# Recurrence gates one job earlier, blocks 3 and 4 around one pair of table loads, and ScalarE evacuating the last half features

## The chip, the cores and the metric

The program runs on all 8 cores of one Trainium2 chip, each core with its own share of the tokens and no exchange between cores. The metric is the device time of the slowest core in microseconds (us). Each core has TensorE (PE, matrix products), VectorE (DVE), ScalarE (ACT), GpSimd (POOL) and SyncE (SP), which here only issues transfers. The engines run their own instruction lists in order and meet at semaphores.

## The reference, cut to what matters

One layer over 1024 latent tokens and 256 context tokens (1280 columns in all). A combined input projection feeds three groups of heads; the change lies in the third and in the projection around it.

```
p = h @ w_in                                   # features r, g (recurrence), h0..h2 (long convolution), q, k, v
xr, xg = split(p_lru)
u  = conv_centred(xr)                          # 4 taps, depthwise
for d in (forward, backward):
    r = sigmoid(u @ wa[d] + ba[d]);  i = sigmoid(u @ wi[d] + bi[d])     # gates
    a = exp(-8 * r * softplus(-lam[d]))
    b = sqrt(1 - a*a) * (i * u)
    h += scan(a, b)                            # h_t = a_t * h_(t-1) + b_t, context first, then latent
y = h * gelu(xg)
```

There are 256 recurrence channels, two tiles of 128, and two directions, so four blocks, numbered 1 to 4 here: block 1 is tile 0 forward (q = 0 in the code), block 2 tile 0 backward, block 3 tile 1 forward, block 4 tile 1 backward.

## The kernel before, in words

**Jobs.** The input projection is cut into jobs j of one feature tile by up to 512 columns; `schedule()` writes their order (`ORDER`, `JOBS`). Jobs 0 to 5 are the two r tiles in three column thirds, jobs 6 to 13 the tiles h0 and h1 in two halves each (these 14 are `SEQ_JOBS`). From job 14 the window features (v, g, h2, q, k) alternate with jobs that multiply modulation weights (`mod_sum`, L2132; jobs 15 and 17 are the first two). TensorE runs jobs strictly in order and writes job j to bank j % 2; each split product is 16 matmuls at L2055 (high weights) and 8 at L2058 (low weights).

**Evacuation.** A bank is reused once the job two before it is evacuated (semaphores `lfree`). VectorE evacuates even jobs below `ACT_ONLY` = 14 (L1468), ScalarE all others (L910), each at one place in its own list.

**Recurrence.** TensorE computes the gate products of one block after jobs 7, 8, 10 and 11 (`GATES_AFTER`, L2071) into banks 2 to 7, which the four blocks share. ScalarE evacuates them through Tanh (`lru_gates`, L924, six instructions), then `lru_decay` makes a by Exp (L931), 1 - a*a by Tanh (L933) and its root by Sqrt (L936). Exp and Tanh run off one table; Sqrt needs another. Forward blocks (1 and 3) share one set of buffers, backward blocks (2 and 4) another, so ScalarE's gates of block 3 wait for VectorE's scan of block 1 (`l_done` 1), and those of block 4 for VectorE's join of block 2 (`l_done` 2). VectorE per block: three products (`lru_input`, L1503 to L1505), the scan (L1509; L1515 and L1516 backward), and for a backward block the join (L1522 to L1529). The list of VectorE goes job by job through `after`: an even job's evacuation, then the recurrence work written behind it. Behind job 13's end it runs `own_input` (L1475) and the short convolutions of the long-convolution input (L1554 to L1556); TensorE turns the first of these, `turn_channels(0)` (L2082), behind job 19.

**Weights.** Each split feature's weights arrive in `raw` by SP (L596), ScalarE makes the high part (`lat_split`, L903), GpSimd or VectorE the low part (`lat_rest`, L1166 on GpSimd). A `raw` half is loaded again only when the low part of the feature two before it is made, and SP issues everything in one order: raw loads of features up to 8 (the second v tile), then, once job 13 is done, the modulation weights of jobs 15 and 17 (L688). So the load of feature 8, the last raw load ahead of the modulation weights, waits for `lat_rest` of feature 6 (the first v tile, job 14).

Of the kernel before, what the change touches and what calls it, by code (L numbers as in the profile page):

```python
# [22 lines left out]
ACT = mybir.ActivationFunctionType  # L23
# [45 lines left out]
FEATS = SEQ_FEATS + WIN_FEATS  # L69
# [46 lines left out]
FIRST = [min(j for j, job in enumerate(JOBS) if job[0] == fi) for fi in range(len(FEATS))]  # L116
LAST = [max(j for j, job in enumerate(JOBS) if job[0] == fi) for fi in range(len(FEATS))]
MOD_JOB = [j for j, job in enumerate(JOBS) if job[0] == MOD]
SEQ_JOBS = FIRST[len(SEQ_FEATS)]
# [2 lines left out]
NTH = {fi: n for n, fi in enumerate(SPLIT)}  # L122
DVE_RESTS = tuple(FEATS.index(feat) for feat in (("k", 0), ("k", 1), ("k", 3), ("v", 3)))
WIN_TURN_BEFORE = {3: 0, 4: 1}
GATES_AFTER = {7: 0, 8: 1, 10: 2, 11: 3}
ACT_ONLY = SEQ_JOBS
LATE_TURNED = (len(JOBS) + 1) // 2 + 1
RSQ2 = math.sqrt(0.5)
FF_CHUNKS = tuple((c * HALF, min(FF, (c + 1) * HALF)) for c in range(-(-FF // HALF)))
# [103 lines left out]
def program(nc, A, out):  # L233
    ctx = ExitStack()
    with ctx:
# [52 lines left out]
        h1 = at("h1", H_ + 8192, [HALF])  # L288
# [34 lines left out]
        l_r = [at("l_r0", 54272, [ALL]), at("l_r1", 90112, [ALL])]  # L323
# [433 lines left out]
        def _(act):  # L757
# [156 lines left out]
            def lru_gates(q):  # L914

                c, d, b = q // 2, q % 2, q % 2
                if q == 0:
                    act.wait_ge(lam_d, 2)
                if q >= 2:
                    act.wait_ge(l_done, q - 1)  # L920
                for g, dst in ((0, l_r[b]), (1, l_i[b])):
                    for part, (o0, w) in enumerate(PARTS):
                        act.wait_ge(l_gp, (q * 2 + g) * 3 + part + 1)
                        act.activation(dst[:, o0:o0 + w], ps[:, 2 + g * 3 + part, 0:w], ACT.Tanh, scale=0.5,  # L924
                                       bias=hbias[:, g * 4 + d * 2 + c:g * 4 + d * 2 + c + 1]).then_inc(l_gate, 1)

            def lru_decay(q, acts):

                c, d, b = q // 2, q % 2, q % 2
                act.wait_ge(l_gate, q * 6 + 6)  # L930
                act.activation(l_a[b][:], l_r[b][:], ACT.Exp, scale=lam[:, 7, d * 2 + c:d * 2 + c + 1],  # L931
                               bias=lam[:, 7, d * 2 + c:d * 2 + c + 1])
                act.activation(l_r[b][:], l_r[b][:], ACT.Tanh, scale=lam[:, 2, d * 2 + c:d * 2 + c + 1],  # L933
                               bias=lam[:, 2, d * 2 + c:d * 2 + c + 1]).then_inc(l_act, 1)
                act.wait_ge(l_act, acts + 1)
                act.activation(l_r[b][:], l_r[b][:], ACT.Sqrt, scale=0.25).then_inc(l_act, 1)  # L936

            def channels_in(c):
                act.wait_ge(c_tp, c + 1)
# [46 lines left out]
            for what, *args in ORDER:  # L986
                if what == "turn":
                    channels_in(args[0])
                if what == "fwd":
                    second_in(args[0], 2 * args[1])  # L990
                    second_in(args[0], 2 * args[1] + 1)
                if what == "inner":
                    act.wait_ge(l_dve, 1)
                    act.activation(l_q[:], l_q[:], ACT.Tanh, scale=0.7978845608028654).then_inc(l_act, 1)
                if what != "job":
                    continue
                j += 1
                fi = JOBS[j][0]
                if fi == MOD:
                    mod_out(j)  # L1000
                    continue
                if j == 5:
                    lat_split(2)
                elif 6 <= j == FIRST[fi] and fi + 1 in SPLIT:
                    lat_split(fi + 1)
                if j == 7:
                    lru_gates(0)
                if j == 9:
                    lru_gates(1)
                if j == 11:  # L1010
                    lru_gates(2)
                if j == FIRST[FEATS.index(("k", 0))]:

                    act.wait_ge(l_done, 4)
                if j % 2 or j >= ACT_ONLY:
                    lat_out(j)
                if j == 3:
                    window_heads(0)
                if j == 5:
                    window_heads(1)  # L1020
                if j == 7:
                    lru_decay(0, 0)
                if j == 9:
                    lru_decay(1, 2)
                if j == 11:
                    lru_decay(2, 4)
                if j == 12:
                    lru_gates(3)
                    lru_decay(3, 6)
            act.wait_ge(ljob, len(JOBS))  # L1030
            evacuated(act, len(JOBS) - 1)
            def key_heads(hp):
# [220 lines left out]
        def _(dve):  # L1253
# [245 lines left out]
            def lru_input(q, acts):  # L1499

                c, b = q // 2, q % 2
                dve.wait_ge(l_act, acts)
                link(dve.scalar_tensor_tensor(l_i[b][:], l_i[b][:], 1.0, l_u[c][:], ALU.add, ALU.mult))  # L1503
                link(dve.scalar_tensor_tensor(l_i[b][:], l_a[b][:], 1.0, l_i[b][:], ALU.add, ALU.mult))
                link(dve.tensor_tensor(l_i[b][:], l_i[b][:], l_r[b][:], ALU.mult))  # L1505

            def lru_forward(q):

                link(dve.tensor_tensor_scan(l_h[:], l_a[0][:], l_i[0][:], 0.0, ALU.mult, ALU.add))  # L1509
                dve.nop().then_inc(l_done, 1)  # L1510

            def lru_backward(q):

                a, i, h = l_a[1], l_i[1], l_r[1]
                link(dve.tensor_tensor_scan(h[:, 0:CTX][:, ::-1], a[:, 0:CTX][:, ::-1], i[:, 0:CTX][:, ::-1], 0.0, ALU.mult, ALU.add))  # L1515
                link(dve.tensor_tensor_scan(h[:, CTX:ALL][:, ::-1], a[:, CTX:ALL][:, ::-1], i[:, CTX:ALL][:, ::-1],  # L1516
                                            h[:, 0:1], ALU.mult, ALU.add))

            def lru_join(q):

                hsum, own = l_a[1][:, 0:SEQ], hown[q // 2][:].rearrange("p (r c) -> p r c", c=BLOCK_C)
                link(dve.tensor_tensor(hsum, l_h[:, CTX:ALL], l_r[1][:, CTX:ALL], ALU.add))  # L1522
                blocks = hsum.rearrange("p (a r b c) -> p a b r c", a=ROWS // BLOCK_R, b=GRID_W // BLOCK_C, c=BLOCK_C)
                for n in range(CORES):
                    part = blocks[:, n // 4, n % 4]
                    if n == 0:
                        link(dve.tensor_scalar(own, part, pick[:, 0:1], None, ALU.mult))
                    else:
                        link(dve.scalar_tensor_tensor(own, part, pick[:, n:n + 1], own, ALU.mult, ALU.add))  # L1529
                dve.nop().then_inc(l_done, 1)  # L1530
# [197 lines left out]
            def gate_own():  # L1728
# [5 lines left out]

            dve.wait_ge(xw_ld, 48)
            after = {0: window_roots, 2: lambda: window_modulate(0), 4: lambda: (window_modulate(1), lru_conv(0)), 6: lambda: lru_conv(1),
                     8: lambda: (lru_input(0, 2), lru_forward(0)), 10: lambda: (lru_input(1, 4), lru_backward(1), lru_join(1)),
                     12: lambda: (lru_input(2, 6), lru_forward(2))}
            for j in range(ACT_ONLY):
                if j % 2 == 0:  # L1740
                    lat_out(j)
                if j in after:
                    after[j]()
            own_input()
            lru_input(3, 8)
            lru_backward(3)
            lru_join(3)
            for c in range(4):
# [608 lines left out]
```

## Time and profile before

| what | value |
| --- | --- |
| median of 3 runs | 538.47 us (530.96 to 571.31) |
| profiled execution | 537.6 us, span of its slowest core (4) 535.8 us |
| spans of cores 0 to 3 | 525.1, 519.2, 522.4, 531.1 us |
| spans of cores 4 to 7 | 535.8, 530.3, 531.6, 534.5 us |
| PE, DVE, ACT, POOL busy on core 4 | 474.6, 403.6, 268.8, 161.3 us |
| DMA | 108.08 MB, mean 202 GB/s |

Times in the rows below are microseconds from the start of a core's span. A row of the engines' order of time gives start, length, engine, line, operation, output <- inputs and the number of instructions merged; square brackets hold the idle time of that engine ahead of it and who ended it. The stretch that the change touches is from 180 to 245 us of 535.8; TensorE is nearly always busy up to 225 us there.

### The profile page before, as it was taken

To read this page: it belongs to the slowest core of one execution; us is meant where nothing else is said; L and a number is where in the kernel's file an instruction comes from. 1 tells how busy PE (TensorE), PEld (TensorE's weight loads), DVE (VectorE), ACT (ScalarE), POOL (GpSimd) and SP (SyncE) were. 2 spreads that over 40 slices of the span, in tenths; PEclk is the share of its full clock that TensorE was granted. 3 is DMA by queue.
4 is the path that set the end of the run, shared out by engine and by line. 5 is a ranking of instruction groups with operands and counts; after the bars stand their busy time and mean duration, and the time that the engine had idled before them with its cause. 6 is when DMAs were issued, how large, how long until landed. Compare 5 with 4: busy or idle time off the path is not lost.

```text
span 535.8 us, 6746 instructions; the slowest of 8 cores (519.2 to 535.8 us)
## 1 busy us (share of the span) xinstructions
PE 474.6 (89%) x2536; PEld 368.3 (69%) x2536; DVE 403.6 (75%) x547; ACT 268.8 (50%) x397; POOL 161.3 (30%) x91
## 2 busy tenths in 40 slices
PE   3399799999899999889999899868979499998994
PEld 0233568888796666777887687668867378877773
DVE  3789755786349666898799945991664869999996
ACT  1576287673333976613223013111568576875872
POOL 0274414765056221020100010000565225434541
PEclk9999699999899999989888788876878879999999
DMA  7599965744402101479988994520979999999941
GB/s 188 175 290 328 320 201 157 216 138 143 114 17 63 35 6 40 110 214 292 285 243 255 279 286 131 191 78 2 288 223 304 326 311 324 313 304 334 344 162 39
DMA packets 77483, 108.08 MB, mean 202 GB/s; under 512 B 4987, under 2 KB 51689, under 8 KB 77323
## 3 DMA queue, kind: packets, MB, share of 16 engines
q1 hardware_dynamic: 76323, 103.80, 62.8%
q10 hardware_dynamic: 1128, 3.85, 2.4%
q8 instruction: 20, 0.33, 0.3%
q14 instruction: 12, 0.10, 0.1%
HBM read 102.58 MB, written 4.73 MB: 200 GB/s over the span
## 4 chain that ended last, share of the span: by engine, by line
PE 48%; DVE 26%; DMA 7%; issue 4%; ACT 2%; SPq 2%; POOL 0%; DVEq 0%; ACTq 0%
DVE wb_lo L506 12%; PE ps L2055 11%; PE ps L2233 6%; PE ps L2058 6%; PE ps L2071 3%; DMA lrows<-larow 3%; PE ps L1936 3%; PE ps L2098 3%; PE ps L1923 2%; PE ps L1943 2%; DMA tb<-in_rpb_win 2%; PE ps L2132 2%; PE ps L2040 2%; PE ps L2110 2%; DMA xin_w<-in_x_win 2%
## 5 line engine op out<-in xcount | busy, mean ns | idle before, releaser
L506 DVE TENSOR_TENSOR wb_lo<-wb,wb_hi 128x1024 fp32r<-128x1024 f32 (+1 forms) x57 | 88.9, 1616 | 4.8 <-ACT wb_hi L1049 4.6
L506 POOL TENSOR_TENSOR wb_lo<-wb,wb_hi 128x1024 fp32r<-128x1024 f32 (+1 forms) x23 | 57.9, 2520 | 73.1 <-ACT wb_hi L1049 73.1
L1049 ACT ACTIVATE wb_hi<-wb 128x1024 fp32r<-128x1024 f32 (+1 forms) x80 | 73.0, 986 | 9.2 <-PE ps L2233 7.5
L1166 POOL TENSOR_TENSOR w_lo<-raw,w_hi 128x1024 fp32r<-128x1024 f32 x10 | 26.1, 2612 | 136.1 <-ACT w_hi L903 136.1
L2055 PE MATMUL ps<-ha_hi,w_hi 128*128 128x512 f32 (+3 forms) x176 | 63.2, 369 | 2.2 <-DVE p_xr L1468 1.9
L2055 PE MATMUL ps<-ha_lo,w_hi 128*128 128x512 f32 (+3 forms) x176 | 61.5, 359 | 0.0
L2055 PEld LDWEIGHTS ps<-ha_hi,w_hi 128*128 128x128 f32 x176 | 36.6, 208 | 12.3 <-issue 6.5
L2055 PEld LDWEIGHTS ps<-ha_lo,w_hi 128*128 128x128 f32 x176 | 36.7, 208 | 2.9
L2233 PE MATMUL ps<-wb_hi,h2T_hi 128*128 128x512 f32 (+1 forms) x96 | 36.8, 390 | 0.0
L2233 PE MATMUL ps<-wb_hi,h2T_lo 128*128 128x512 f32 (+1 forms) x96 | 36.4, 386 | 0.0
L2058 PE MATMUL ps<-ha_hi,w_lo 128*128 128x512 f32 (+3 forms) x176 | 35.7, 347 | 0.0
L2058 PEld LDWEIGHTS ps<-ha_hi,w_lo 128*128 128x128 f32 x176 | 29.8, 197 | 3.0
L1173 POOL TENSOR_TENSOR w_lo<-raw,w_hi 128x1024 fp32r<-128x1024 f32 x8 | 19.5, 2442 | 38.8 <-ACT w_hi L805 38.8
L1568 DVE TENSOR_TENSOR fx<-fx 128x512 f32<-128x512 f32 x50 | 30.4, 684 | 0.3
L983 ACT ACTIVATE larow<-ps 128x256 f32<-128x256 f32 x16 | 6.2, 385 | 47.0 <-DMA lrows<-larow 34.5
L2132 PE MATMUL ps<-lada,silp 128*32 128x256 f32 x256 | 20.3, 442 | 7.8 <-DMA lada<-in_ada_w 4.0
L2233 PE MATMUL ps<-wb_lo,h2T_hi 128*128 128x512 f32 (+1 forms) x96 | 22.8, 376 | 1.5 <-DVE wb_lo L506 1.5
L2055 PE MATMUL ps<-hw_hi,w_hi 128*128 128x384 f32 x64 | 23.9, 373 | 0.0
L2055 PE MATMUL ps<-hw_lo,w_hi 128*128 128x384 f32 x64 | 23.0, 360 | 0.0
L2058 PE MATMUL ps<-hw_hi,w_lo 128*128 128x384 f32 x64 | 14.9, 383 | 7.9 <-DVE w_lo L1686 7.9
L910 ACT ACTIVATE vT<-ps 128x384 f32<-128x384 f32 (+1 forms) x8 | 3.5, 438 | 35.6 <-PE ps L2058 35.6
L2233 PEld LDWEIGHTS ps<-wb_hi,h2T_hi 128*128 128x128 f32 x96 | 18.9, 197 | 3.6 <-issue 0.3
(295 smaller groups left out, 1118.1 us busy)
## 6 DMA issues: line engine op xcount, KB each, us to landing
wb<-in_ffn_w_gu SPq DMA_DIRECT2D x10, 2048.0 KB, 15.0
lada<-in_ada_w SPq DMA_DIRECT2D x32, 512.0 KB, 6.6
raw<-in_w_in SPq DMA_DIRECT2D x22, 512.0 KB, 6.6
wb<-in_ffn_w_down SPq DMA_DIRECT2D x5, 2048.0 KB, 11.7
ada<-in_ada_w SPq DMA_DIRECT2D x4, 2048.0 KB, 21.5
raw<-in_ktab SPq DMA_DIRECT2D x8, 512.0 KB, 6.9
spec<-kev SPq DMA_DIRECT2D x32, 128.0 KB, 2.3
kf<-spec SPq DMA_DIRECT2D x16, 256.0 KB, 6.0
```

Of the source, the lines that this page charges most:

```text
L506: engine.tensor_tensor(piece(i, p, wb_lo), piece(i, p, wb), piece(i, p, wb_hi).bitcast(F32), ALU.subtract).then_inc(signal, 1)
L1049: act.activation(piece(i, p, wb_hi), piece(i, p, wb), ACT.Copy).then_inc(wp_hi, 1)
L1166: pool.tensor_tensor(w_lo[:, b, :], raw[:, fi % 2, :], w_hi[:, b, :].bitcast(F32), ALU.subtract).then_inc(llo, 1)
L1173: pool.tensor_tensor(w_lo[:, n % 2, :], raw[:, n % 2, :], w_hi[:, n % 2, :].bitcast(F32), ALU.subtract).then_inc(klo, 1)
L1568: link.mark(dve.tensor_tensor(rows(out), rows(a), rows(b), op))
L1936: ins = pe.matmul(bank(k), w_hi[:, x, k * P:(k + 1) * P], eo_lo[:, k, r, :], start=False, stop=last and k in (TILE[4], TILE[7]))
L2055: pe.matmul(dst, w_hi[:, b, k * P:(k + 1) * P], x[:, k, a:z], start=k == 0 and n == 0, stop=False)
L2058: ins = pe.matmul(dst, w_lo[:, b, k * P:(k + 1) * P], hi[:, k, a:z], start=False, stop=k == KT - 1)
L2071: ins = pe.matmul(ps[ee, 2 + g * 3 + part, 0:w_], l_w[ee, g * 4 + d * 2 + c, :], l_u[c][ee, o0:o0 + w_], start=True, stop=True)
L2098: ins = pe.matmul(ps[:, 2 + (2 * i) % 6 + e, r * HY:(r + 1) * HY], tabs[part][:, 2 * (i % 2) + e, r, :], p_hy[:, 2 * o:2 * o + 2, b * P:(b ...
L2132: ins = pe.matmul(ps[32 * (k % 4):32 * (k % 4) + 32, j % 2, 0:MOD_W], silp[:, k, :], lada[n % 2][k // 4][:, k % 4, :], start=k < 4, stop=k ...
L2233: ins = pe.matmul(ps[:, banks[b], 0:width], left(k)[x], chunk(i, ring)[:, k, b * width:(b + 1) * width], start=first and k == lo == x == 0 ...
```

## The change

`GATES_AFTER` moves the gate products of blocks 3 and 4 from behind jobs 10 and 11 to behind jobs 9 and 10. `ACT_ONLY` falls from 14 to 10 (the first job of tile h1,0), so jobs 10 and 12 are evacuated by ScalarE and not by VectorE. `lru_decay` loses its Sqrt to a new `lru_root`. ScalarE's list at job 10 becomes: weight split of feature 5, gates of block 3, evacuation of job 10, decay of block 3; at job 11: gates of block 4, evacuation of job 11, decay of block 4, then the roots of blocks 3 and 4 one behind the other; at job 12: weight split of feature 6, evacuation of job 12. Before, it was at job 11: gates of block 3, evacuation of job 11, decay and root of block 3; at job 12: weight split of feature 6, gates, decay and root of block 4. VectorE does its recurrence work of blocks 1 to 4, up to the products of block 4, without an evacuation between, and `own_input` behind them.

```diff
-GATES_AFTER = {7: 0, 8: 1, 10: 2, 11: 3}
-ACT_ONLY = SEQ_JOBS
+GATES_AFTER = {7: 0, 8: 1, 9: 2, 10: 3}
+ACT_ONLY = FIRST[FEATS.index(("h1", 0))]
...
-            def lru_decay(q, acts):
+            def lru_decay(q):
...
-                act.wait_ge(l_act, acts + 1)
-                act.activation(l_r[b][:], l_r[b][:], ACT.Sqrt, scale=0.25).then_inc(l_act, 1)
+
+            def lru_root(q, acts):
+
+                act.wait_ge(l_act, acts)
+                act.activation(l_r[q % 2][:], l_r[q % 2][:], ACT.Sqrt, scale=0.25).then_inc(l_act, 1)
...
+                if j == 10:
+                    lru_gates(2)
                 if j == 11:
-                    lru_gates(2)
+                    lru_gates(3)
...
                 if j == 7:
-                    lru_decay(0, 0)
+                    lru_decay(0)
+                    lru_root(0, 1)
                 if j == 9:
-                    lru_decay(1, 2)
+                    lru_decay(1)
+                    lru_root(1, 3)
+                if j == 10:
+                    lru_decay(2)
                 if j == 11:
-                    lru_decay(2, 4)
-                if j == 12:
-                    lru_gates(3)
-                    lru_decay(3, 6)
+                    lru_decay(3)
+                    lru_root(2, 6)
+                    lru_root(3, 7)
...
-                     8: lambda: (lru_input(0, 2), lru_forward(0)), 10: lambda: (lru_input(1, 4), lru_backward(1), lru_join(1)),
-                     12: lambda: (lru_input(2, 6), lru_forward(2))}
+                     8: lambda: (lru_input(0, 2), lru_forward(0), lru_input(1, 4), lru_backward(1), lru_join(1),
+                                 lru_input(2, 7), lru_forward(2), lru_input(3, 8))}
...
             own_input()
-            lru_input(3, 8)
             lru_backward(3)
             lru_join(3)
```

## Rows read from the trace of the kernel before

**Rows 1.** Chain that ended last, core 4: start, length, what.

```profile
215.87 0.69 DVE p_hy L1468
...
243.21 1.13 PE ps L2082 x8
```

**Rows 2.** TensorE in order of time, core 4, 225 to 245 us.

```profile
229.51 1.93 PE L2132 MATMUL ps<-lada,silp 128*32 128x256 f32 x16 [4.05 <-DMA lada<-in_ada_w]
...
240.85 1.55 PE L2058 MATMUL ps<-hw_hi,w_lo 128*128 128x384 f32 x8
243.21 1.13 PE L2082 MATMUL ps<-ident,conv 128*128 128x128 f32 x8 [0.81 <-DVEq L1557]
```

**Rows 3.** The same view, core 5.

```profile
224.32 1.07 PE L2132 MATMUL ps<-lada,silp 128*32 128x256 f32 x16 [1.31 <-DMA lada<-in_ada_w]
...
240.76 1.94 PE L2082 MATMUL ps<-ident,conv 128*128 128x128 f32 x8 [4.87 <-DVEq L1557]
```

**Rows 4.** ScalarE in order of time, core 4, jobs 9 to 12.

```profile
194.82 1.27 ACT L936 ACTIVATE l_r<-l_r 128x1280 f32<-128x1280 f32 x1
...
199.86 1.64 ACT L924 ACTIVATE l_i<-ps,hbias 128x256 f32<-128x256 f32 x3
205.76 0.60 ACT L910 ACTIVATE p_hy<-ps 128x512 f32<-128x512 f32 x1 [4.26 <-PE ps L2058]
...
207.60 1.45 ACT L933 ACTIVATE l_r<-l_r,lam 128x1280 f32<-128x1280 f32 x1
209.07 1.28 ACT L936 ACT_TABLE_LOAD   x1
210.36 1.28 ACT L936 ACTIVATE l_r<-l_r 128x1280 f32<-128x1280 f32 x1
211.54 1.04 ACT L903 ACTIVATE w_hi<-raw 128x1024 fp32r<-128x1024 f32 x1
...
213.89 1.63 ACT L924 ACTIVATE l_r<-ps,hbias 128x256 f32<-128x256 f32 x3
215.41 1.64 ACT L924 ACTIVATE l_i<-ps,hbias 128x256 f32<-128x256 f32 x3
```

**Rows 5.** VectorE in order of time, core 4, jobs 10 to 13.

```profile
195.66 0.69 DVE L1468 TENSOR_SCALAR p_hy<-ps 128x512 f32<-128x512 f32 x1 [5.29 <-PE ps L2058]
...
197.78 3.52 DVE L1504 SCALAR_TENSOR_TENSOR l_i<-l_a,l_i 128x1280 f32<-128x1280 f32 x1
...
207.56 2.67 DVE L1529 SCALAR_TENSOR_TENSOR hown<-l_a,pick,hown 128x128 f32<-128x128 f32 x7
...
218.00 1.49 DVE L1504 SCALAR_TENSOR_TENSOR l_i<-l_a,l_i 128x1280 f32<-128x1280 f32 x1
```

**Rows 6.** GpSimd in order of time, core 4: low weights of features 5 and 6.

```profile
197.11 2.84 POOL L1166 TENSOR_TENSOR w_lo<-raw,w_hi 128x1024 fp32r<-128x1024 f32 x1 [12.48 <-ACT w_hi L903]
212.66 2.39 POOL L1166 TENSOR_TENSOR w_lo<-raw,w_hi 128x1024 fp32r<-128x1024 f32 x1 [12.70 <-ACT w_hi L903]
```

**Rows 7.** SP's queue in order of time, core 4, 205 to 222 us.

```profile
215.08 0.37 SPq L596 DMA_DIRECT2D raw<-in_w_in  x1
221.31 0.92 SPq L688 DMA_DIRECT2D lada<-in_ada_w  x2
```

**Rows 8.** Stages: PE, PEld, DVE, ACT, POOL busy (count), PEclk, DMA share, GB/s; DMA issues: KB, us to landing.

```profile
227.00:231.00 4.00, 1.49 (x16) 0.75 (x16) 3.90 (x4) 0.00 (x0) 0.00 (x0) 0.82 0.99 338
...
raw<-in_w_in SPq DMA_DIRECT2D x1, 512.0 KB, 3.9
```

**Rows 9.** Order of time, core 4, 300 to 317 us: TensorE twice, VectorE once.

```profile
303.44 1.26 PE L2132 MATMUL ps<-lada,silp 128*32 128x256 f32 x16 [2.14 <-ACT larow L983]
308.16 8.58 PE L2110 MATMUL ps<-fx,tabs 128*128 128x256 f32 x32
...
305.74 2.49 DVE L1623 SCALAR_TENSOR_TENSOR fx<-fx 128x512 f32<-128x512 f32 x4
```

**Rows 10.** TensorE in order of time, core 3, around 304 us.

```profile
304.12 1.94 PE L2132 MATMUL ps<-lada,silp 128*32 128x256 f32 x16 [4.07 <-DMA lada<-in_ada_w]
```

## The prediction, made before the result was known

> **What bounds the kernel now.** I read four views: the chain of waits to find the line that sets the end, TensorE's order of time to see where it stands still on that line, the lists of ScalarE, VectorE, GpSimd and SP around the change, and the stages for the transfers. In the chain the reader is to see that from job 12's evacuation at 215.87 to TensorE's first turn at 243.21 the line runs through VectorE alone [rows 1]: products and scan of block 3, `own_input`, block 4, its join and the first short convolution. TensorE over the same stretch stands still twice on core 4: 4.05 us for the modulation weights of job 15, and 0.81 us at the turn, for VectorE [rows 2]. On core 5 the weights cost only 1.31 us and the turn 4.87 us [rows 3]. So two things reach the turn almost together, VectorE's recurrence and the first modulation weights; whichever is later sets it. Behind the turn TensorE works nearly without a gap. At 308 us it takes up the inverse transform (308.16) while VectorE's last scaling for it ends at 305.74 + 2.49 = 308.23 [rows 9]; both engines are on the line there, so a shift of the turn goes on to the end unless an idle stretch takes it up.
>
> **ScalarE.** Up to the gates of block 3, which end at 199.86 + 1.64 = 201.50 [rows 4], its list keeps its times: block 1's scan, which they wait for, is over before VectorE's idle time ahead of 195.66 [rows 5]. Then come the evacuation of job 10 and Exp, 207.60 - 205.76 = 1.84, and Tanh to the next instruction, 209.07 - 207.60 = 1.47 [rows 4]: ScalarE is free at 204.8. Now it meets the wait that the change has moved. The gates of block 4 need the join of block 2, and that ends at 207.56 + 2.67 = 210.23 [rows 5]. Taking job 10's evacuation from VectorE does not bring the join forward: block 2's products need its root, done at 194.82 + 1.27 = 196.09, and the evacuation of 0.69 that started at 195.66 was over as early [rows 4, 5]; I count 0.1 at most. Before, the gates of block 4 met the same join, but behind the root of block 3; now that root is queued behind the wait, and VectorE waits for it. No load stands ahead of these gates any more, as Exp and Tanh share a table and no Sqrt has come between. From 210.23: gates 215.41 + 1.64 - 213.89 = 3.16, evacuation of job 11 with Exp 1.84, Tanh 1.47, table load 1.29, Sqrt 1.28, all of [rows 4], in sum 9.04: the root of block 3 is there at 219.27, where it was at 210.36 + 1.28 = 211.64. The two loads saved, 2.56 us, come partly behind this point and partly in ScalarE's idle time. Between Tanh and the Sqrt the trace shows the load alone, 1.28 us, with the next instruction right behind it [rows 4].
> The Trainium skill (ScalarE: Activation LUTs, What ACT_TABLE_LOAD costs) adds a drain of about 1.38 us to each switch. By it the root would come 1.4 us later and the total would be 6.1 above before instead of 4.7; the rows show no such gap, and I take theirs.
>
> **VectorE.** Its second half began at 216.56, right behind job 12's evacuation [rows 1], and now begins at 219.27: 2.7 later, although two evacuations of 0.69 are off its list. `own_input` only changes its place. But ScalarE's weight split of feature 6, then at 211.54, now follows both roots: 219.27 + 1.18 for the second Sqrt (211.54 - 210.36) and 1.04 for the split make 221.5. GpSimd's low weights follow it, as 212.66 follows 211.54 before [rows 4, 6]. There they ran while VectorE waited; now they run inside its products of block 3. What that costs is seen at block 2: with GpSimd's work of 197.11 beside it the second product took 3.52, without it 1.49 at 218.00 [rows 5, 6]. The bounds are 0, if only a scan or the start of an instruction is met, and GpSimd's own 2.84; I take 2.03, the difference of the two rows. The short convolution reaches TensorE 2.7 + 2.0 = 4.7 later, with 2.7 to 5.5 as bounds.
>
> **SP and the transfers.** The low weights of feature 6 also free the buffer for the raw load of feature 8, which stands ahead of the modulation weights in SP's one queue. That load was issued at 215.08, the modulation weights at 221.31 [rows 7]. Now GpSimd ends at 221.5 + 2.39 to 2.84, that is 223.9 to 224.3 [rows 6]; with 0.37 for the raw issue [rows 7] the modulation weights go out at about 224.7, 3.4 later (3.0 at the least). The raw load, which had the wires to itself before, now runs ahead of them: 0.52 MB at the 338 GB/s of this stretch is an estimate of 1.5 us; the bounds are 0 and the 3.9 us that it took alone from issue to landing [rows 8]. I take 5.0 in all, with 3.0 to 7.3 as bounds. TensorE, which reached the turn at 240.85 + 1.55 = 242.40 [rows 2], gets there at 247.4 (245.4 to 249.7).
>
> **TensorE.** The moved gate products cost the same at either place, and their banks are free in time, since block 2's gates leave them on ScalarE before job 9 ends and block 3's by 201.50, as before. Job 12, which ended at 215.87 [rows 1], needs job 10's evacuation, done at 202.1: covered. Job 13 needs that of job 11, which now stands behind the gates of block 4: 210.23 + 3.16 + 0.60 = 214.0, some 1.8 before TensorE asks at the end of job 12; if the join came 2 us later, this would show. Job 14 starts behind job 13, whose end released SP at 221.31 [rows 7]; it needs the split (221.5) and job 12's evacuation (222.1) and loses some 0.9; the wait for the modulation weights, 4.05 before [rows 2] and longer now, hides it.
>
> **Sum.** The turn comes at 243.21 + 4.7 = 247.9, set by VectorE, with TensorE there 0.5 earlier; on core 5 VectorE alone decides, for TensorE was ready 4.87 earlier [rows 3], and 5.0 against 4.7 hardly change that. Bounds are +2.7 (245.9) and +6.5 (249.7). Behind it 2.14 us of idle time at 303.44 [rows 9] could be won back at the best, so the case runs from +0.6 to +6.5. The profiled execution took 537.6 (span 535.8 and 1.8 around it), 0.9 below the median of 538.47. **Forecast: 537.6 + 4.7 = 542.3**, its own range 538.2 to 544.1. Chance 0.65.
>
> **Rivals.** (a) *The delay is taken up.* The turn is late, but the idle stretches behind it, 2.14 here and 4.07 on core 3 [rows 9, 10], belong to transfers that do not move, and the end stays within 1 us: 538. Against it: these transfers are issued from TensorE's own progress, and they also start later here. Chance 0.15. (b) *Faster, by ScalarE's shorter list.* Two loads less, and VectorE freed of two evacuations: if the join of block 2 were done when ScalarE is free at 204.8, the root of block 3 would come at 213.85, and VectorE would start 2.7 earlier than 216.56. The point from which this decides is a join before 207.5. Core 5 would win 2.7, but core 4 no more than the 0.81 that its turn waits [rows 2]: 536.8. Against it: the join ends at 210.23 [rows 5], and even without GpSimd's 2.03 in block 2 it would be 208.2. Chance 0.05. The Trainium skill's rule to batch activations by table set (ScalarE: Activation LUTs, Table sets: the hidden batching unit) speaks for this one. (c) *Transfers fall behind for longer.* The modulation weights of the later jobs use two buffers in turn; if the late start and the raw load make TensorE wait once or twice more as on core 3, at 4.07 each [rows 10], it is 546.4 or 550.4. For it: the share of the DMA engines is 0.99 in this stretch [rows 8]. Chance 0.15. That the loads are not shared after all would cost 1.28 at block 4's root, which VectorE needs only behind three products and the scan of block 3, and changes nothing.
>
> **Numbers.** The range reaches from (b) and (a) to (c), with the 0.9 of the median and room below for the run of 530.96 that was shown: 533 to 550. About 2% (10.8 us) is what a measurement of this kernel can tell from no change. No case is faster by that: 0.02, for stray runs. Slower by it needs the far end of (c): 0.10. Within it: 0.88.
>
> **What would show it.** In the changed profile: ScalarE idle from about 205 to 210 ahead of block 4's gates, ended by VectorE's join; VectorE idle from 210 to 219, ended by the Sqrt; one load ahead of two Sqrts; a product of block 3 near 3.5 us beside GpSimd; the modulation weights issued at 224 to 225 and TensorE's idle time ahead of job 15 near 8 us on core 4; the first turn at 247 to 249. The forecast is wrong if VectorE starts block 3 before 216.5, or if the turn is late and the gap to before shrinks below 2 us by 330.

## The result, and the profile after

| | before | after |
| --- | --- | --- |
| median | 533.64 us (20 runs, 528.78 to 571.31) | 537.68 us (20 runs, 533.69 to 543.38) |
| profiled execution | 537.6 us, span 535.8 us (core 4) | 538.16 us, span 536.4 us (core 1) |
| PE, DVE, ACT, POOL busy, slowest core | 474.6, 403.6, 268.8, 161.3 us | 456.0, 404.8, 266.3, 162.2 us |

The ratio after to before is **1.0087, 95% interval 1.005 to 1.0123**: 4.6 us slower (0.0087 x 533.64), inside the 2% that count as no change; the interval runs from 2.7 to 6.6 us. The forecast was 4.7 us slower, on the base of a profiled execution of 537.6; that lay 4.0 above the median of before as the 20 runs now give it, and so the forecast time of 542.3 lies 4.6 above the 537.68 measured, while the difference is as forecast.

The two profiled executions can't be set side by side by their spans: before, cores 4 to 7 had a mean granted clock of 0.907 to 0.913, after, all eight had 0.952 or more. So I compare points of the recurrence, of which VectorE's and SP's come within 0.3 us of each other on all eight cores of a profile. They are counted from the start of ScalarE's last three gate instructions of block 3 (`l_i`; 199.86 in [rows 4], 199.06 below). All rows of core 1 after are therefore to be moved by +0.80 to be set beside those of core 4 before.

The order of time of **ScalarE** after, core 1 (start, length, engine, line, operation, output <- inputs, count, idle time ahead and who ended it), shows the moved wait:

```profile
199.06 1.65 ACT L924 ACTIVATE l_i<-ps,hbias 128x256 f32<-128x256 f32 x3
200.56 0.64 ACT L910 ACTIVATE p_hy<-ps 128x512 f32<-128x512 f32 x1
...
202.39 1.49 ACT L933 ACTIVATE l_r<-l_r,lam 128x1280 f32<-128x1280 f32 x1
209.45 1.63 ACT L924 ACTIVATE l_r<-ps,hbias 128x256 f32<-128x256 f32 x3 [5.57 <-DVEq L1538]
210.97 1.64 ACT L924 ACTIVATE l_i<-ps,hbias 128x256 f32<-128x256 f32 x3
...
214.29 1.49 ACT L933 ACTIVATE l_r<-l_r,lam 128x1280 f32<-128x1280 f32 x1
215.79 1.28 ACT L939 ACT_TABLE_LOAD   x1
217.09 2.58 ACT L939 ACTIVATE l_r<-l_r 128x1280 f32<-128x1280 f32 x2
219.57 1.04 ACT L903 ACTIVATE w_hi<-raw 128x1024 fp32r<-128x1024 f32 x1
```

After block 3's decay (L933) ScalarE has nothing to do for 5.57 us: the next entry of its list is block 4's gates, and VectorE's join of block 2 (L1538 is its signal) is not done. Block 3's root, ready to run at 203.9, is the first half of the 2.58 at 217.09. One load at 215.79 serves two roots, and the split of feature 6 (L903) comes behind both.

**VectorE** and **GpSimd** of the same core, in order of time:

```profile
206.68 2.68 DVE L1537 SCALAR_TENSOR_TENSOR hown<-l_a,pick,hown 128x128 f32<-128x128 f32 x7
218.40 1.49 DVE L1511 SCALAR_TENSOR_TENSOR l_i<-l_i,l_u 128x1280 f32<-128x1280 f32 x1 [9.04 <-ACT l_r L939]
219.92 1.49 DVE L1512 SCALAR_TENSOR_TENSOR l_i<-l_a,l_i 128x1280 f32<-128x1280 f32 x1
221.45 3.57 DVE L1513 TENSOR_TENSOR l_i<-l_i,l_r 128x1280 f32<-128x1280 f32 x1
225.05 2.83 DVE L1517 TENSOR_TENSOR_SCAN l_h<-l_a,l_i 128x1280 f32<-128x1280 f32 x1
```

```profile
220.70 2.97 POOL L1174 TENSOR_TENSOR w_lo<-raw,w_hi 128x1024 fp32r<-128x1024 f32 x1 [21.62 <-ACT w_hi L903]
```

VectorE stands still 9.04 us for the root, then pays 3.57 instead of 1.49 for the third product, while GpSimd makes the low weights of feature 6.

The **chain that ended last** on core 1 (start, length, what) runs from those low weights through SP's queue into TensorE:

```profile
220.70 2.98 POOL w_lo L1174
223.69 0.37 SPq L596
224.11 0.58 SPq L688
224.73 9.34 DMA lada<-in_ada_w
...
234.21 1.94 PE ps L2139 x16
...
247.64 0.88 PE ps L2089 x8
```

On this core TensorE comes late to the turn (L2089) by the modulation weights alone. On six others it still waits there for VectorE (core 0 is like core 1). **TensorE** in order of time, first core 1, then core 4:

```profile
234.21 1.94 PE L2139 MATMUL ps<-lada,silp 128*32 128x256 f32 x16 [8.62 <-DMA lada<-in_ada_w]
...
247.48 1.04 PE L2089 MATMUL ps<-ident,conv 128*128 128x128 f32 x8
```

```profile
233.63 1.94 PE L2139 MATMUL ps<-lada,silp 128*32 128x256 f32 x16 [6.13 <-DMA lada<-in_ada_w]
...
249.25 1.13 PE L2089 MATMUL ps<-ident,conv 128*128 128x128 f32 x8 [2.81 <-DVEq L1565]
```

Here is where each point stands, in us from the common start, on all eight cores:

| point | before | after | shift |
| --- | --- | --- | --- |
| VectorE starts block 3 | 16.6 | 19.3 | +2.7 |
| modulation weights issued | 21.4 to 21.5 | 25.0 to 25.1 | +3.6 |
| job 15 starts on TensorE | 26.9 to 30.7, mean 28.3 | 32.2 to 35.5, mean 33.6 | +5.3 |
| first short convolution done | 43.1 to 43.3 | 47.8 to 48.1 | +4.5 to +4.9 |
| first turn | 43.3 to 44.2 | 48.0 to 48.4 | +3.9 to +5.1, mean 4.7 |
| from the turn to the end | mean 284.1 (cores 0 to 3) | mean 283.7 (all) | -0.4, within the scatter |

The last row takes the cores whose granted clock was 0.946 or more, where single cores range from 279.4 to 290.2: such means of four and of eight cores could hide a shift of 1 or 2 us. On the way there the shift still stands. The first inverse transform (L2110 before, [rows 9]; L2117 after) starts at a mean of 106.4 on cores 0 to 3 before and of 110.2 on all cores after, 3.9 later, and VectorE's next scaling (L1623; L1631), near 341 on the scale of core 4, ends at 141.4 and 145.2 (the same means), 3.8 later. The turn is late by what was expected, and little of it is given back.

### The profile page after: what moved, and what is told of

It reads as the page before. It is cut to its first block, busy times and chain, and to the rows that moved or that the text cites. A ratio compares the mean times of both kernels' runs of the same rounds, so it can differ in the third digit from the quotient of the medians.

```text
span 536.4 us, 6744 instructions; the slowest of 8 cores (524.0 to 536.4 us)
## 1 busy us (share of the span) xinstructions
PE 456.0 (85%) x2536; PEld 353.4 (66%) x2536; DVE 404.8 (75%) x545; ACT 266.3 (50%) x397; POOL 162.2 (30%) x91
## 4 chain that ended last, share of the span: by engine, by line
PE 40%; DVE 21%; DMA 16%; issue 7%; SPq 2%; ACT 2%; POOL 1%; DVEq 0%; ACTq 0%; POOLq 0%
DVE wb_lo L506 12%; PE ps L2062 10%; PE ps L2065 5%; DMA lada<-in_ada_w 5%; DMA lrows<-larow 4%; PE ps L2078 3%; PE ps L2240 3%; DMA wb<-in_ffn_w_gu 3%; PE ps L1943 3%; PE ps L1930 2%; PE ps L1950 2%; DMA late_out<-late_rows 2%; PE ps L2139 2%; PE ps L2105 2%; DMA xin_w<-in_x_win 2%
## 5 line engine op out<-in xcount | busy, mean ns | idle before, releaser
L2062 PEld LDWEIGHTS ps<-ha_hi,w_hi 128*128 128x128 f32 x176 | 35.8, 204 | 11.8 <-issue 5.7
L1576 DVE TENSOR_TENSOR fx<-fx 128x512 f32<-128x512 f32 x50 | 30.4, 688 | 0.3
L2139 PE MATMUL ps<-lada,silp 128*32 128x256 f32 x256 | 18.0, 400 | 14.3 <-DMA lada<-in_ada_w 12.6
L2062 PE MATMUL ps<-hw_lo,w_hi 128*128 128x384 f32 x64 | 21.7, 338 | 0.0
L2139 PEld LDWEIGHTS ps<-lada,silp 128*32 128x32 f32 x256 | 7.3, 112 | 20.2 <-issue 10.2
```

The source lines that it names most:

```text
L1576: link.mark(dve.tensor_tensor(rows(out), rows(a), rows(b), op))
L2062: pe.matmul(dst, w_hi[:, b, k * P:(k + 1) * P], x[:, k, a:z], start=k == 0 and n == 0, stop=False)
L2139: ins = pe.matmul(ps[32 * (k % 4):32 * (k % 4) + 32, j % 2, 0:MOD_W], silp[:, k, :], lada[n % 2][k // 4][:, k % 4, :], start=k < 4, stop=k ...
```

## The experiments

Two delays reach the turn side by side: VectorE's (block 3's root behind the moved wait, and GpSimd beside it) and that of the transfers (feature 6's split late, so the raw load of feature 8, so the modulation weights). **Theory**: either alone keeps the turn late, and the evacuations on ScalarE are themselves a gain. **Rivals**: one of the two is all of it; or the loss comes of the evacuations or the gate products one job up. The experiments ran on three chips (numbered 2, 13 and 8), where pairs of cores had a lower granted clock for long stretches. So the times of whole kernels are read with the table at the end of this section, and the verdicts rest on the points of the recurrence.

**The kernel before once more**, as a measure of that.

> The kernel before, unchanged, for a second profile beside the others on one chip. Counted from the start of ScalarE's second half of block 3's gates, the first profile had block 3's products at 16.6 us, the first short convolution ended at 43.1 to 43.3, the modulation weights issued at 21.45, job 15 at 26.9 to 30.7 and the first turn at 43.3 to 44.2. All theories expect the same numbers again within 0.2, job 15 within its spread.

Measured: 554.78 us, median of 2, with mean granted clocks from 0.82 to 0.93 on its cores. The points are those of before: job 15 at 26.8 to 29.7, the turn at 43.3 to 43.6. So the points repeat to some tenths though the execution they are taken from lasted 545.12 us, 7.5 more than the first profile of the same kernel; job 15 stays within its spread.

**VectorE's delay undone.**

```diff
                 if j == 10:
                     lru_decay(2)
+                    lru_root(2, 5)
                 if j == 11:
                     lru_decay(3)
-                    lru_root(2, 6)
                     lru_root(3, 7)
...
-                                 lru_input(2, 7), lru_forward(2), lru_input(3, 8))}
+                                 lru_input(2, 6), lru_forward(2), lru_input(3, 8))}
```

> The changed kernel, with the root of block 3 put straight behind its decay, into ScalarE's idle time ahead of the gates of block 4; the gates of block 4 then need a table load of 1.29 again. VectorE's half of the delay is undone, the transfers' half is left. Theory (two delays side by side): block 3's products start with the join at 10.4 instead of 19.3, the first short convolution ends at 39.7 instead of 47.9, but the modulation weights still go out at 25.2 and TensorE reaches the turn by itself at 45 to 48.5, now without waiting for VectorE on any core; the time falls by only about 1.6 us from the changed kernel, ratio to before 1.005. Rival V (VectorE's wait alone): the turn at 43.3 or sooner and a ratio of 1.000 or under. Rival S (SP's queue alone): the time of the changed kernel, 1.009.

Measured: VectorE starts block 3 at 10.4, right behind its join, and the convolution is done at 38.3 instead of 47.9. But the turn comes at 44.4 to 47.9 and on no core waits for VectorE: TensorE still waits for the modulation weights, issued at 23.5. Order of time of TensorE, core 0, and of ScalarE, core 0:

```profile
228.64 1.93 PE L2139 MATMUL ps<-lada,silp 128*32 128x256 f32 x16 [5.90 <-DMA lada<-in_ada_w]
...
241.96 1.04 PE L2089 MATMUL ps<-ident,conv 128*128 128x128 f32 x8
```

```profile
203.25 1.28 ACT L939 ACTIVATE l_r<-l_r 128x1280 f32<-128x1280 f32 x1
204.54 1.28 ACT L924 ACT_TABLE_LOAD   x1
207.52 1.63 ACT L924 ACTIVATE l_r<-ps,hbias 128x256 f32<-128x256 f32 x3 [1.69 <-DVEq L1538]
```

Against the expectation the convolution was done at 38.3, not at 39.7, and the weights went out at 23.5, not at 25.2: the load for the gates' Tanh, which the early root brings back, is done at 205.82, in the idle time ahead of the wait for the join, and costs nothing. The median is 539.07 us (7 runs); at like clock (below) that is no gain over the kernel before, 524.2 beside 523.3. The transfers alone hold the turn back, here to a mean of 45.7, 2.2 later than before. That is less than the whole of their delay, as the edit also sends the weights out 1.5 us sooner than the change did.

**The transfers' delay undone**: in SP's list the raw load of feature 8 goes behind the modulation weights of the first two jobs that need them; the rest of the change as it stands.

```diff
-            for fi in range(2, len(SEQ_FEATS) + 3):
+            for fi in range(2, len(SEQ_FEATS) + 2):
                 lat_raw(fi)
...
             mod_weights(0)
             mod_weights(1)
+            lat_raw(len(SEQ_FEATS) + 2)
```

> The changed kernel, with the raw load of feature 8 issued behind the first four modulation weight loads instead of ahead of them. The transfers' half of the delay is undone, VectorE's half is left. Theory: the modulation weights go out at 21.5 again and job 15 starts at 27 to 31, but the turn waits for VectorE on every core, for 4 us and more where job 15 is early, and comes at 48.1 as in the changed kernel; ratio to before 1.008. Rival V: the same, 1.009. Rival S: the turn at 43.5 and a ratio of 1.000.

Measured: the weights go out at 21.4 as before the change, job 15 starts at 26.8 to 31.4, and the turn stays at 48.0 to 48.2: on every core TensorE now waits 2.2 to 6.9 us there, for VectorE. TensorE, core 0:

```profile
221.42 1.07 PE L2140 MATMUL ps<-lada,silp 128*32 128x256 f32 x16 [0.43 <-DMA lada<-in_ada_w]
...
242.67 1.12 PE L2090 MATMUL ps<-ident,conv 128*128 128x128 f32 x8 [2.23 <-DVEq L1566]
```

The two cores of it at a granted clock of 0.955 and more took 329.2 and 332.4 us from the common start to the end, beside a mean of 331.9 after. VectorE alone keeps the turn where the change had put it.

**Both undone** (the two edits above together).

> Both edits together: root of block 3 early, and the raw load of feature 8 behind the modulation weights. Theory: VectorE's first short convolution ends at 39.7 to 40, TensorE gets to the turn at 40 to 44 by the weights of job 15; some 3 us sooner than the kernel before on the cores that waited for VectorE there, level with it on the others; ratio to before 0.996, from 0.992 to 1.000. Rival V: what e1 gives. Rival S: what e2 gives. If the turn is 3 us sooner and the ratio stays at 1.000, the modulation weights behind the turn take the gain back.

Measured: weights at 21.4, convolution at 38.3 to 40.4, the turn at 40.5 to 42.5, on one core (2, at a lower clock) 45.0. TensorE, core 0:

```profile
221.21 1.07 PE L2140 MATMUL ps<-lada,silp 128*32 128x256 f32 x16 [1.20 <-DMA lada<-in_ada_w]
...
234.94 1.13 PE L2090 MATMUL ps<-ident,conv 128*128 128x128 f32 x8 [2.42 <-DVEq L1566]
```

With both gone the turn is up to 3 us ahead of the kernel before, and its four cores at a mean granted clock above 0.95 (0, 1, 4, 5) end 320.3 to 323.2 us after the common start, some 10 less than after. The earlier turn makes 7.3 of that; the rest may be their clock, 0.957 to 0.976 beside 0.952 to 0.961 after. So neither rival that names one delay alone holds. The gate products one job up, which stay in this kernel, bring no loss that shows at the turn; no run has them alone.

**The changed kernel once more**, on chip 13.

> The changed kernel, unchanged, as the companion of the next three on one chip. Counted from the start of ScalarE's second half of block 3's gates: block 3's products at 19.3 us, first short convolution ended at 47.9, modulation weights out at 25.05, job 15 at 32.2 to 35.5, the turn at 48.0 to 48.4; ratio to before 1.009. All theories expect this.

Measured: 542.74 us (14 runs), ratio 0.9957 (0.9869 to 1.0045) to the kernel before there, where 1.009 was expected; the points repeat: weights at 25.0, the turn at 48.0 to 48.7, on four cores with no wait for VectorE. The ratio doesn't repeat that of the first comparison, though the points do; the lower granted clock of the kernel before is the likely reason (below).

**The evacuations alone**: the kernel before, with jobs 10 and 12 evacuated by ScalarE, the one of job 12 behind block 4's root.

```diff
-ACT_ONLY = SEQ_JOBS
+ACT_ONLY = FIRST[FEATS.index(("h1", 0))]
...
-                if j % 2 or j >= ACT_ONLY:
+                if (j % 2 or j >= ACT_ONLY) and j != 12:
...
                 if j == 12:
                     lru_gates(3)
                     lru_decay(3, 6)
+                    lat_out(j)
...
-                     8: lambda: (lru_input(0, 2), lru_forward(0)), 10: lambda: (lru_input(1, 4), lru_backward(1), lru_join(1)),
-                     12: lambda: (lru_input(2, 6), lru_forward(2))}
+                     8: lambda: (lru_input(0, 2), lru_forward(0), lru_input(1, 4), lru_backward(1), lru_join(1),
+                                 lru_input(2, 6), lru_forward(2))}
```

> The kernel before with one part of the change alone: ScalarE evacuates jobs 10 and 12 (job 12 behind the root of block 4), VectorE's recurrence runs without an evacuation between; gates, roots and weight splits keep their old order. Theory (the evacuations are a gain, the moved roots are the loss): block 3's products start at 12.4 instead of 16.6, right behind its root; block 4's at 23.4 instead of 25.6, held by its root; the first short convolution ends at 41, the modulation weights still go out at 21.45, and the turn comes at 41 to 43.5; ratio to before 0.996. Rival E (the evacuations by ScalarE cost the time): the turn later than 43.3, ratio over 1.003.

Measured: block 3 starts at 11.8 instead of 16.6, the convolution is done at 40.2 to 40.4 (on core 0 at 38.4), the turn comes at 40.4 to 42.3. (ScalarE's gates, the common start, are 0.49 later themselves here, behind the evacuation of job 10; these numbers have the 0.49 added.) VectorE in order of time, core 0:

```profile
209.63 1.49 DVE L1504 SCALAR_TENSOR_TENSOR l_i<-l_i,l_u 128x1280 f32<-128x1280 f32 x1 [1.57 <-ACT l_r L936]
211.15 3.57 DVE L1505 SCALAR_TENSOR_TENSOR l_i<-l_a,l_i 128x1280 f32<-128x1280 f32 x1
214.76 1.49 DVE L1506 TENSOR_TENSOR l_i<-l_i,l_r 128x1280 f32<-128x1280 f32 x1
...
236.37 2.65 DVE L1555 TENSOR_SCALAR conv<-p_hy,colB 128x1024 f32<-128x1024 f32 x1 [0.15 <-DVE conv L1557]
```

VectorE no longer waits for TensorE's job 12 ahead of block 3, but for the root alone, 1.57 us. In the kernel before it stood still there for 5.64 us, ended by TensorE and not by the root; the row of [rows 1] at 215.87, in VectorE's order of time on core 4:

```profile
215.87 0.69 DVE L1468 TENSOR_SCALAR p_hy<-ps 128x512 f32<-128x512 f32 x1 [5.64 <-PE ps L2058]
```

It pays the same 3.57 beside GpSimd and is some 3 us ahead all the same. At the turn the evacuations on ScalarE are the part of the change that wins.

**The raw load alone late**: the kernel before, with the load of feature 8 held until job 13 is done, right ahead of the modulation weights.

```diff
-            for fi in range(2, len(SEQ_FEATS) + 3):
+            for fi in range(2, len(SEQ_FEATS) + 2):
                 lat_raw(fi)
 
             sp.wait_ge(ljob, SEQ_JOBS)
+            lat_raw(len(SEQ_FEATS) + 2)
```

> The kernel before, with only the raw load of feature 8 held back until job 13 is done, so that it runs just ahead of the modulation weights as in the changed kernel; nothing is changed on ScalarE or VectorE. It measures what that load costs the weights behind it. Theory: the weights go out at 21.9 and job 15 starts 1.5 to 2 later than before on each core, 28.5 to 32.5; on cores where VectorE decided the turn nothing moves (43.3), on those with late weights the turn comes at up to 45.5; ratio 1.001 to 1.004. Rival R (the load costs nothing in front): job 15 only 0.4 later. Rival S (the queue alone made the whole delay): the turn at 46 and over on all cores, ratio 1.006 and over.

Measured: weights issued at 21.9 (+0.4, the issue of the load), job 15 at 29.2 to 33.0, mean 30.1: from issue to start 8.25 us, beside 6.9 before and 8.5 after. The load ahead of the weights costs 1.4 us, where I had estimated 1.5. The turn stays at 43.2 to 43.8 on seven cores, as VectorE is not done before 43.0 there and covers most of it (on two it is still VectorE that TensorE waits for, on five TensorE is 0.3 to 0.5 behind it), and goes to 47.2 on core 0, where TensorE waited 7.44 us ahead of job 15.

**The split first**: the changed kernel with block 3's root early, and feature 6's split ahead of job 11's evacuation and the gates of block 4; SP's list as it stands.

```diff
-                elif 6 <= j == FIRST[fi] and fi + 1 in SPLIT:
+                elif 6 <= j == FIRST[fi] and fi + 1 in SPLIT and j != 12:
                     lat_split(fi + 1)
...
                 if j == 11:
-                    lru_gates(3)
+                    lat_split(6)
...
                 if j == 11:
+                    lru_gates(3)
                     lru_decay(3)
```

> The changed kernel with both causes undone on ScalarE alone, SP's order untouched: the root of block 3 straight behind its decay, and the weight split of feature 6 ahead of the gates of block 4 (both wait for about the same moment: job 11's end and block 2's join). GpSimd's low weights then fall beside block 3's products, whose end nobody waits for. Theory: block 3's products at 10.4, block 4's at 20.3, the first short convolution at 37.2 to 39.3, the modulation weights out at 21.45, the turn at 39.5 to 43.5 by the arrival of the weights of job 15; ratio to before 0.990 to 0.997. Rival: the extra millisecond part on ScalarE (1.05 us for the split ahead of the gates) delays block 4's root and so the turn past 43.3; ratio 1.000 or over.

(The "millisecond part" in it is a slip; the 1.05 us of the split are meant.) Measured: the weights go out at 21.4 and the turn comes at 41.2 to 42.8. So the transfers can be mended from ScalarE's list as well. The ratio to the kernel before is 0.9841 (0.9712 to 0.9971), to be read with the clocks below. Block 4 came at 22.1, not at 20.3; ScalarE, core 0, shows why:

```profile
203.25 1.28 ACT L939 ACTIVATE l_r<-l_r 128x1280 f32<-128x1280 f32 x1
207.75 1.06 ACT L903 ACTIVATE w_hi<-raw 128x1024 fp32r<-128x1024 f32 x1 [3.23 <-PE ps L2066]
208.72 0.58 ACT L910 ACTIVATE p_hy<-ps 128x512 f32<-128x512 f32 x1
209.32 1.28 ACT L924 ACT_TABLE_LOAD   x1
210.61 1.63 ACT L924 ACTIVATE l_r<-ps,hbias 128x256 f32<-128x256 f32 x3
```

The split waits for TensorE to leave the old high weights (L2066), and the load for Tanh stands behind it, in no idle time: here it is paid.

**Two of the three best once more**, side by side on one chip.

> The kernel before with ScalarE's evacuations of the last half features alone, once more, for an interval. On cores at undisturbed clock its mean span was 520.9 us beside 523.8 of the kernel before on the same chip. If the two delays are the loss and the evacuations a gain, it is 2 to 4 us faster than the kernel before: ratio 0.992 to 0.996. If the evacuations were worth nothing, 1.000; if the earlier difference came of the clock alone, either side of 1.

> The changed kernel with block 3's root ahead of the wait and the raw load of feature 8 behind the modulation weights, once more, for an interval. Its first turn came 1 to 3 us ahead of that of the kernel before. If the turn passes through to the end, ratio 0.993 to 0.997, as for the evacuations alone; if the saving is lost behind the turn, 1.000.

Measured: 540.77 us (7 runs) for the evacuations alone, without an interval, and 538.41 us (8 runs) for both delays undone, ratio 0.9831 (0.9792 to 0.987), beside 546.0 us (11 runs) before. The turn is at 40.6 to 40.9 in the one (the 0.49 added again) and at 40.6 to 44.6 in the other, where on cores 2, 5 and 6 TensorE started job 15 as late as 30.4 to 31.1.

That ratio is not the edits' doing alone. On each of the three chips the kernel before had the lowest mean granted clock over all cores and runs, 0.912, 0.914 and 0.895, beside 0.926 to 0.947 of the others, and even the late raw load, which can only delay, comes out at 0.9908 (0.9849 to 0.9966). So the core spans themselves are set side by side: the mean of all cores whose mean granted clock was 0.95 or more, and, since even among these a higher clock goes with a shorter span, the straight line through all core spans against their clock, read at 0.95. The kernel before on the same chip stands beside each. The median of all runs of each, with that of the kernel before, is in the last column.

| kernel | cores at 0.95 or more, us (count) | line at 0.95, us | before: the same two | medians, this / before |
| --- | --- | --- | --- | --- |
| after (first comparison) | 527.7 (116) | 529.9 | only the profiled run | 537.68 / 533.64 |
| after, again | 527.0 (53) | 529.5 | 523.8 (52), 525.1 | 542.74 / 543.99 |
| VectorE's delay undone | 524.2 (38) | 527.2 | 523.3 (21), 524.4 | 539.07 / 544.32 |
| transfers' delay undone | 525.8 (16) | 529.2 | 523.3, 524.4 | 548.21 / 544.32 |
| both undone | 521.4 (32) | 524.3 | 523.3, 524.4 | 536.57 / 544.32 |
| both undone, again | 521.5 (25) | 523.8 | 524.8 (9), 524.1 | 538.41 / 546.0 |
| split first | 521.2 (36) | 523.6 | 523.8, 525.1 | 537.58 / 543.99 |
| evacuations alone | 520.9 (28) | 523.3 | 523.8, 525.1 | 535.57 / 543.99 |
| evacuations alone, again | 520.0 (20) | 522.5 | 524.8, 524.1 | 540.77 / 546.0 |
| raw load late | 523.2 (63) | 526.8 | 523.8, 525.1 | 541.46 / 543.99 |

By the first two columns the change costs 3.2 to 4.4 us. With VectorE's delay alone undone 0.9 to 2.8 of it are left, with the transfers' alone 2.5 to 4.8, that is, no gain that can be told from none; with both undone the kernel is 0.1 to 3.3 ahead of the kernel before, 5 to 6 less than after. The evacuations alone are 1.6 to 4.8 us ahead of the kernel before. That they beat both kernels is likely and not settled: the two columns differ by as much as the gain, and no interval of a comparison at equal clock stands behind it (a mean of the first column is good to 0.4 to 1.4 us, one standard error, if its cores are taken as independent). That these kernels are faster by their medians is not shown either, as the clocks differ.

## Why the prediction held, and where it did not

**The moved wait** is as forecast: block 3's root was expected at 219.27 on the scale of core 4 and VectorE started at 218.40 + 0.80 = 219.20; ScalarE's idle time, VectorE's idle time and the one load ahead of two roots are where they were looked for. The experiment with the early root brings VectorE's start of block 3 from 19.3 to 10.4.

**The table loads.** Between the end of Tanh (L933) at 214.29 + 1.49 = 215.78 and the root at 217.09 after, the load alone stands, 1.28 us, as in [rows 4]. The Trainium skill (ScalarE: Activation LUTs, What ACT_TABLE_LOAD costs) adds a drain of some 1.38 us, by which the root would come at 220.6 on that scale, an estimate from that page's figure; the measured 219.20 decides for the rows. The two loads saved were worth little: the one for Tanh costs nothing where ScalarE has to wait anyway, as the experiment with the early root shows.

**GpSimd beside VectorE.** I took 2.03 us, measured 3.57 - 1.49 = 2.08. The rows show how: GpSimd begins at 220.70, inside the second product, which still takes its 1.49; the third, begun at 221.45, ends 1.35 after GpSimd's end (225.02 against 223.67), close to its own whole length. GpSimd, which began 0.71 before the second product was over, took 2.97 itself, where it takes 2.39 beside an idle VectorE [rows 6]. Whoever begins second stands still. The Trainium skill (SBUF — State Buffer, Who interferes with whom) says that a VectorE instruction with two inputs from SBUF contends with a GpSimd instruction that reads SBUF, and that the one issued first keeps the shared pair of ports for its whole length; the trace agrees, with 1.49 for the second product and 3.57 for the third.

**The transfers.** Issue at 224.11 + 0.80 = 224.9, forecast 224.7. TensorE's delay at job 15 was forecast as 5.0 (3.0 to 7.3): the mean of the cores is 5.3, but single cores run from 3.0 to 8.2, so the upper bound was too near. The step that **missed** is who sets the turn. I had VectorE there, with TensorE 0.5 earlier. On cores 0 and 1 it is TensorE, late by the transfers, and core 1 is the slowest of the profiled execution; on chip 13 it is so on four cores of eight. And of core 4 I said that it would stand still near 8 us ahead of job 15: it was 6.13, and the 8.62 are core 1's. VectorE's delay of 4.8 and the transfers' of 5.3, means over the cores, are so nearly equal that the size of the sum did not suffer; that is luck, as within the bounds stated, 2.7 to 5.5 and 3.0 to 7.3, either could have come out 2 us behind the other.

**Job 14** lost 0.68 us on core 1 (TensorE's wait for the evacuation of job 12), where I had 0.9; the longer wait for the weights hid it.

**Behind the turn** the sum let the shift go through to the end. The cores agree on average (284.1 and 283.7 us from the turn to the end), and the sign of being wrong, a gap under 2 us by 330, did not come: it was 3.9 near 306 and 3.8 near 341. But that core 1 is the slowest is rival (c) on one core: its chain goes on through transfers,

```profile
274.94 6.49 DMA lada<-in_ada_w
...
283.10 9.80 DMA lada<-in_ada_w
...
295.11 8.13 DMA lrows<-larow
303.30 5.42 DMA lrows<-larow
```

and ends some 6 us behind the mean of the others (288.9 against 283.0 from the turn to the end), as core 3 did before [rows 10], so this need not come of the change. So the agreement of the two profiled executions' times, 537.6 and 538.16, is partly chance: the slowest core before was late by its clock, the slowest after by these transfers. That the 4.6 us of the ratio have the same reason as the turn is what the core spans say (3.2 to 4.4); it is not shown to the last microsecond.

Rival (a) would have kept the end within 1 us. The first comparison has at least 2.7 (that on chip 13, at unequal clocks, can't tell) and the spans 3.2 to 4.4 against 4.7 at the turn, so at most some 1.5 us was taken up. Rival (b), a gain, needed the join of block 2 before 207.5; it ended at 209.36 + 0.80.

What I did not see is that the change holds a gain, which the moved wait spends: VectorE's evacuation of job 12, the row at 215.87 on which I began the chain, ends a wait for TensorE ahead of block 3. I counted the 0.69 us of the evacuation and not the 4.2 us between the root (211.64) and it, although both times stand in the forecast.

## What to carry to other kernels

When an instruction that waits is moved up an engine's list, ask what stands behind it that was ready earlier, and who waits for that: here one root, 12 us later than it could have run (18.0 instead of 6.1 from the common start) and VectorE's block 3 9 us later with it, for the sake of a table load. Look at each evacuation for what it waits for and not for how long it takes; handing two evacuations of 0.69 us to an engine with idle time moved the next block up by nearly 5 us, as one of them was a wait for TensorE. Where two delays reach the same point nearly together, undoing one shows little; undo both before judging either.

## What the runs showed of the hardware

- A table load is not held back by the wait of the activation behind it: with the root early, the load ran at 204.54, in idle time, and the gates at 207.52, when VectorE signalled (core 0).
- GpSimd's pass over a weight tile costs a busy VectorE about 2 us, also in short instructions: a `TENSOR_SCALAR` of 0.81 us took 2.65 in the experiment with the evacuations alone, and seven instructions of 128x128 took 4.91 in all on core 4 after, instead of 2.68. Beside an idle VectorE [rows 5, 6] it costs nothing.
- The granted clock falls for pairs of cores together, and the price stands in the same rows: in this stretch of the evacuations alone, again, cores 0 and 1 had 0.98 and 1.00, cores 2 and 3 0.81 both, cores 4 and 5 0.81 both. Ahead of it these six had done the same: from 200 to 320 TensorE was busy for 108.5 to 111.6 of 120 us at 0.99 to 1.00, so these rows do not show what sets the fall off. Stages (PE, PEld, DVE, ACT and POOL busy with counts, then PEclk, DMA share, GB/s), first core 0, then core 2:

```profile
420.00:520.00 100.00, 87.62 (x411) 70.95 (x409) 90.54 (x72) 64.06 (x81) 40.35 (x16) 0.98 0.78 251
```

```profile
420.00:520.00 100.00, 100.00 (x417) 84.29 (x416) 70.86 (x67) 65.69 (x80) 45.23 (x17) 0.81 0.76 261
```

At 0.98 TensorE is busy 87.62 of 100 us; at 0.81 it is busy without a gap, and the last stretch, from the transposes at L2287 (408.6 and 414.0) to the end, takes 115.4 us instead of 107.7. Why the kernel before met this more often than the others on three chips is open.
